# First stage of an encoder trunk handed to its head pairs by per-bank counts instead of a meeting of all engines

## The chip, the cores and the metric

One core of a Trainium2 chip runs the kernel. The metric is device time in microseconds (us) from one launch, the median of several runs. TensorE (PE) multiplies, VectorE (DVE) and ScalarE (ACT) do elementwise work and empty the eight PSUM banks, GpSimd (POOL) does small elementwise work, and SyncE (SP) issues the loads. PEld is TensorE's loading of stationary operands. Each engine works through its own list in order, and semaphores tie the lists together.

## The reference

```
for i in range(DEPTH):                       # DEPTH = 2, x is (1, 512, 1024) float32
    h = rms_norm(x, norm_mix_g[i])
    if i % 2 == 0: mix = rwkv7_time_mix(h, ...)      # layer 0
    else:          mix = mla_mix(h, ...)             # layer 1
    x = x + mix
    x = x + expert_choice_ffn(rms_norm(x, norm_ffn_g[i]), ...)

# rwkv7_time_mix
xx = centred_shift(h) - h
xr, xw, xk, xv, xa, xg = [h + xx * mu[i] for i in range(6)]
r, k, v = xr @ w_r, xk @ w_k, xv @ w_v
g = sigmoid(xg @ g1) @ g2
kk = k * k_k, normalised in each head of 64
for direction in range(2):
    w_log = -softplus(-(w0 + tanh(xw @ w1) @ w2)) - 0.5;  decay = exp(-exp(w_log))
    a = sigmoid(a0 + (xa @ a1) @ a2);  k_d = k * (1 + (a - 1) * k_a)
    y += wkv7_scan(r, decay, k_d, v, -kk, kk * a, reverse=(direction == 1))
    bonus += sum(r * k_d * r_k) * v
out = ((group_norm(y) + bonus) * g) @ w_o
```

Only the start of layer 0 is touched by the change: the norm, the six mixes, the low-rank products and the hand-over to the scans.

## The kernel before

The 512 tokens lie in four tiles of 128 rows, the 1024 features in eight chunks. The **first stage** (functions `start_...`, one for each engine) squares the four row tiles on ScalarE, takes inverse roots on GpSimd (`start_pool`), and makes the normed rows `h_rows` on VectorE (L765). TensorE turns each tile (jobs `tr`, L671) and multiplies it with a band of neighbours for the shift (jobs `dx`, L678); ScalarE and VectorE empty those banks (L728 and `turned`, L770). The vector parameters are turned once (job `cols`, L666 on TensorE, copied by L776). After four `turned` VectorE makes the mixes (L793), on which the low-rank products (L687) and the projections r, k and v of head pair 0 (L548) run on TensorE. `prep_dve` then builds the operands of pair 0, direction 0 and then 1 (its last instruction is L653). The gate's low-rank product is a job `ga` (L687) and four quarters `gb4` (L712), which a further product `gb` adds (L718).

VectorE also makes constant patterns in this stage: `masks_dve` from integers that GpSimd lays down, and `levels_dve`, five level masks of three short instructions each (L479, L481, L484). GpSimd makes two further masks (`masks_pool`).

The **pairs** follow (`pairs_...`): eight head pairs, for each of them masked products of the operands (`across`: jobs LR and MR of both directions, L833), turns (L824, L863), the bonus (L908), five levels of a block inverse (jobs X and U, L853) with the projections of the next pair between them (L548), and a chain over chunks. VectorE masks the products (L1285), GpSimd makes the first blocks from LR (L1237, L1239), VectorE turns them (L1297).

A PSUM bank passes between engines by counts: `Jobs` gives each job its bank and the number of its use, and `full` and `free` semaphores count. The table `pj` is that of the first stage, `rj` that of the pairs, and each began at zero. Between the stages all engines meet: each drains, adds to `arrive` (L385) and waits for `go` (L387); GpSimd waits for them, clears the semaphores of the first stage and lets them go (L393 to L405). The load queue meets too, so the loads for pair 1 are issued behind the meeting (L1378, L1382, L1384).

Of the kernel before, what the change touches and what calls it, by code (L numbers as in the profile page):

```python
# [13 lines left out]
P = 128  # L14
# [12 lines left out]
CH = 64  # L27
# [38 lines left out]
def trunk(nc, a):  # L66
    with ExitStack() as ctx:
# [271 lines left out]
        start_sems = [sq_ready, rstd_ready, h_ready, consts_ready, mix_ready, gate_ready]  # L339
# [115 lines left out]

        def masks_dve(dve):
            nc.vector.memset(in_chunk, 1.0)
            dve.wait_ge(consts_ready, 1)
            nc.vector.tensor_tensor(ii[:, P:2 * P], ii[:, 0:P], jj[:, 0:P], ALU.bitwise_xor)
            dve.drain()  # L460
            nc.vector.memset(in_chunk.rearrange("p (c j) -> p c j", j=CH)[:, :, 0:1], 0.0)
# [5 lines left out]
            xor64 = cx[:, 2 * P:2 * P + CH]  # L467
            for q in half:
                nc.vector.tensor_copy(xor64[q, :], xor[q, q])
                for d in range(2):  # L470
                    nc.vector.tensor_copy(strict_incl[d][q, :, :], wide_mask[q, d, :, q])
            dve.drain()

        def levels_dve(dve):
            xor64 = cx[:, 2 * P:2 * P + CH]
            nc.vector.tensor_scalar(eye, xor64, 1.0, None, ALU.is_lt)
            nc.vector.tensor_scalar(level_mask[:, LEVELS, :], xor64, 2.0, None, ALU.is_lt)
            for n in range(LEVELS):
                nc.vector.tensor_scalar(cx[:, P:P + CH], xor64, float(2 ** (n + 2)), None, ALU.is_lt)  # L479
                dve.drain()  # L480
                nc.vector.scalar_tensor_tensor(level_mask[:, n, :], xor64, float(2 ** (n + 1)), cx[:, P:P + CH],  # L481
                                               ALU.is_ge, ALU.mult)
                dve.drain()
                nc.vector.tensor_tensor(level_mask[:, n, :], level_mask[:, n, :], eye, ALU.add)  # L484
                dve.drain()

# [10 lines left out]

        order = []  # L500
# [24 lines left out]
        rj = Jobs(order + [(("yT", NPAIR), 6)])  # L525
        order = []
        for t in range(NT):
            order += [(("tr", t, i), 2 * (t % 2) + i) for i in range(2)] + [(("dx", t, i), 4 + 2 * (t % 2) + i) for i in range(2)]
            order += [("cols", 4)] if t == 1 else []
        order += [("w", 5), ("a", 6), (("w0", 0), 2), (("a0", 0), 3), (("r", 0), 0), (("k", 0), 1), (("v", 0), 4), (("kn", 0), 7),  # L530
                  (("w1", 0), 2), (("a1", 0), 3), ("ga", 5), ("gb4", 6), ("gb", 7)]
        pj = Jobs(order)
# [9 lines left out]
        def proj_piece(pe, jb, name, u, k):  # L542

            n = {"r": 0, "k": 1, "v": 2}[name]
            if k == 0:
                pe.wait_ge(ld_proj[name], 16 * (u + 2 if jb is rj else 1))
            b = open_job(pe, jb, (name, u)) if k == 0 else ps[jb[(name, u)][0]]
            last = nc.tensor.matmul(b[:, :], w_sl[:, n, k, :], xmix[n][:, k, :], start=(k == 0), stop=(k == ND - 1))  # L548
            if k == ND - 1:
                last.then_inc(full[jb[(name, u)][0]], 1)  # L550

        def prep_pe(pe, piece, jb, u):
# [3 lines left out]
            if piece[0] == "kn":  # L556

                b = open_job(pe, jb, ("kn", u))
                pe.wait_ge(ksq_ready, u + 1)
                nc.tensor.matmul(b[:, :], head_ones, kraw, start=True, stop=True).then_inc(full[jb[("kn", u)][0]], 1)  # L560
# [6 lines left out]
        def prep_act(act, piece, jb, u):  # L567
# [3 lines left out]
            if piece[0] == "k":  # L571
                b = job_full(act, jb, ("k", u))
                act.wait_ge(cols_ready, u + 1)
                nc.scalar.activation(kraw, b[:, :], ACT.Square, scale=pc[:, V_KK:V_KK + 1]).then_inc(ksq_ready, 1)
                nc.scalar.copy(kT, b[:, :]).then_inc(free[jb[("k", u)][0]], 1)
            if piece[0] == "kkn":
                act.wait_ge(knorm_clamped, u + 1)
# [3 lines left out]
            if piece[0] == "wa":  # L581
                d = piece[1]
                act.wait_ge(cols_ready, u + 1)
# [3 lines left out]
            if piece[0] == "cum":  # L587
                act.wait_ge(cum_ready, 2 * u + piece[1] + 1)
# [12 lines left out]
        def prep_dve(dve, piece, jb, u, par):  # L601
# [7 lines left out]
            if piece[0] == "kkn":  # L609
                dve.wait_ge(knorm_root, u + 1)  # L610
                nc.vector.tensor_tensor(kkn, kkn, rk_cols, ALU.mult)
                dve.drain()
# [23 lines left out]
            if piece[0] == "ops" and (0 in piece[2] or 1 in piece[2]):  # L636
                dve.wait_ge(exps_ready, 2 * u + d + 1)
# [23 lines left out]
        def start_pe(pe):  # L661
            for t in range(NT):
# [10 lines left out]
                if t == 0:  # L673
                    pe.wait_ge(consts_ready, 1)
# [6 lines left out]
            pe.wait_ge(ld_lora, 16 * 6)  # L681
# [26 lines left out]
            prep_pe(pe, ("wa", 1), pj, 0)  # L708
            low_rank("ga", g1_sb, 0, P, xmix_g, mix_ready, 5 * ND)
# [4 lines left out]
            last.then_inc(full[pj["gb4"][0]], 1)  # L714
            job_read(pe, pj, "gb4")
            pe.wait_ge(consts_ready, 2)
# [3 lines left out]
        def start_act(act):  # L720
# [16 lines left out]
            nc.scalar.copy(vT, b[:, :])  # L737
            prep_act(act, ("wa", 1), pj, 0)
            prep_act(act, ("cum", 1), pj, 0)
            for name, dst, m in (("ga", gate_a, P), ("gb", gate_b, GATE - P)):  # L740
# [4 lines left out]
                nc.scalar.activation(dst[0:m, :], b[0:m, :], ACT.Tanh, scale=0.5).then_inc(gate_ready, 1)  # L745
# [15 lines left out]
        def start_dve(dve):  # L761
            dve.wait_ge(ld_gain[0], 16)
            for t in range(NT):
# [7 lines left out]

            turned(0)
            masks_dve(dve)
# [6 lines left out]
            levels_dve(dve)  # L780
# [114 lines left out]
        def pairs_pe(pe):  # L895
            for u in range(NPAIR):
# [6 lines left out]
                if u:  # L903
                    pe.wait_ge(operands_ready, 2 * u)
                across(pe, "LR", Bt[0], 0, u)
                across(pe, "LR", Bt[1], 1, u)
                b = open_job(pe, rj, ("bonus", u))
                nc.tensor.matmul(b[:, :], head_ones, rk_cols, start=True, stop=True).then_inc(full[rj[("bonus", u)][0]], 1)  # L908
                if u:
                    job_read(pe, rj, ("v", u - 1))  # L910
                plain = lambda v: (lambda m: v[:, m * P:(m + 1) * P])
                turn(pe, ("vt", u), plain(vT))
                turn_by_heads(pe, 0, u)
# [163 lines left out]
                for n in range(1, NCH):  # L1077
# [8 lines left out]
                    if n == 1:  # L1086
                        pe.wait_ge(ld_gate, (u + 1) * 32)
# [41 lines left out]
        def pairs_act(act):  # L1129
            for u in range(NPAIR):  # L1130
# [146 lines left out]
        def pairs_dve(dve):  # L1277
            for u in range(NPAIR):
# [12 lines left out]
                masked("LR", 1, LRB[1])  # L1291
                b = job_full(dve, rj, ("bonus", u))
# [115 lines left out]
        FIRST_OUT_BANK = 7  # L1408
        ojs += [Jobs([(name, FIRST_OUT_BANK if name == ("out", 0, 0) else bank) for name, bank in order + routing])]
# [89 lines left out]
        def out_act(act, n):  # L1499
# [10 lines left out]
            def scaled(t):  # L1510
                act.wait_ge(h_ready, t + 1)
# [34 lines left out]
        def out_pool(pool, layer):  # L1546
# [11 lines left out]
            def inverse_root(t):  # L1558
                pool.wait_ge(sq_ready, t + 1)
# [72 lines left out]
        def route_dve(dve, layer):  # L1632
            oj = ojs[layer]
            dve.wait_ge(rstd_ready, NT)
# [827 lines left out]
        def _(pool):  # L2462
# [8 lines left out]
            meet_pool(pool, start_sems + prep_sems, everyone)  # L2471
# [13 lines left out]
        def _(pe):  # L2485
            meet(pe, "pe")
            start_pe(pe)
            meet(pe, "pe")
# [12 lines left out]
        def _(act):  # L2501
            meet(act, "act")
            start_act(act)
            meet(act, "act")
# [13 lines left out]
        def _(dve):  # L2518
            meet(dve, "dve")
            start_dve(dve)  # L2520
            meet(dve, "dve")
# [13 lines left out]
        def _(sp):  # L2535
# [12 lines left out]
            for lo, hi in ((0, GATE // 2), (GATE // 2, GATE)):  # L2548
                sp.dma_start(g1_sb[:, :, lo:hi], a["rw_g1"][0].rearrange("(k p) n -> p k n", p=P)[:, :, lo:hi]).then_inc(ld_lora, 16)
# [34 lines left out]
            sp.wait_ge(ld_gate, 16 * 2 * NPAIR)  # L2584
# [58 lines left out]
```

## Time and profile before

| what | value |
|---|---|
| median of 3 runs | 1911.95 us (1909.57 to 1915.86) |
| the profiled execution | 1912.8 us, of which its span (first to last instruction) 1911.0 us |
| busy TensorE, VectorE, ScalarE, GpSimd | 93%, 43%, 29%, 8% of the span |
| mean granted TensorE clock | 0.979 of full |

Times in the rows below are microseconds from the start of the span. A row of the timeline is a run of equal instructions: start, length, engine, line, operation, output and inputs, how many, and in brackets how long the engine had been idle and what ended that. A projection or a mix of one 128x512 chunk is one instruction in the program; a float32 matrix product shows as two records.

### The profile page before, as it was taken

The numbers are of one execution on the slowest core, as the hardware profiler recorded it, in microseconds if no ns is written. First come the engines' busy times: TensorE is split into PE (matmuls) and PEld (weight loads), VectorE is DVE, ScalarE is ACT, GpSimd is POOL, SyncE is SP. The second block draws the span as 40 slices with busy tenths as digits, with TensorE's granted clock in tenths as the row PEclk, the third lists the DMA queues.
The fourth block names the chain that finished last, engine by engine and source line by source line (L and its number), as shares of the span: only waits on it lengthen the run. The fifth ranks groups of instructions, "written<-read, shape, count | busy, mean of one in ns | idle before, by whom it ended". The sixth has DMA issues, their size and how long they took to land.

```text
span 1911.0 us, 40303 instructions
## 1 busy us (share of the span) xinstructions
PE 1768.1 (93%) x17576; PEld 894.3 (47%) x17576; DVE 818.2 (43%) x1562; ACT 559.6 (29%) x1161; POOL 152.8 (8%) x230
## 2 busy tenths in 40 slices
PE   6999999999899599999988998999995999999988
PEld 4455665566555243333333355666543333333333
DVE  7766776766653512222112133777514222122212
ACT  2456555645632201111110123555420111101110
POOL 2101110111010200000000011111120000000000
PEclk9999999999999799999999998999997999999999
DMA  4101101110212999999999952000276999999998
GB/s 130 37 19 37 44 25 35 36 45 25 107 70 93 373 364 427 427 427 427 428 426 428 420 199 111 24 24 25 71 305 249 428 427 427 428 427 428 426 427 345
DMA packets 92184, 459.69 MB, mean 241 GB/s; under 512 B 16997, under 2 KB 50154, under 8 KB 68202
## 3 DMA queue, kind: packets, MB, share of 16 engines
q1 hardware_dynamic: 89994, 449.78, 58.0%
q0 software_dynamic: 2016, 7.34, 1.0%
q8 instruction: 140, 2.29, 0.5%
q14 instruction: 34, 0.28, 0.0%
HBM read 449.23 MB, written 7.86 MB: 239 GB/s over the span
## 4 chain that ended last, share of the span: by engine, by line
PE 68%; DMA 12%; issue 7%; DVE 4%; ACT 3%; SPq 2%; DVEq 1%; POOL 1%; POOLq 1%; another core or an unknown queue 0%; ACTq 0%; PEldq 0%
PE banks L1768 24%; DMA arena<-in_moe_w_down 12%; PE banks L548 9%; PE banks L1790 5%; PE banks L1421 4%; PE banks L853 3%; PE banks L2343 3%; PE banks L2208 2%; PE banks L2368 1%; PE banks L833 1%; SPq L1945 1%; PE banks L2356 1%; PE banks L1736 1%; PE banks L824 1%; SPq L1950 1%
## 5 line engine op out<-in xcount | busy, mean ns | idle before, releaser
L1768 PE MATMUL banks<-arena 128*64 128x512 f32 x2944 | 654.9, 599 | 34.7 <-DMA arena<-in_moe_w_down 22.1
L1768 PEld LDWEIGHTS banks<-arena 128*64 128x64 f32 x2944 | 209.0, 137 | 443.4 <-issue 410.4
L1933 DVE TENSOR_TENSOR arena<-arena,banks 128x512 f32<-128x512 f32 x128 | 88.0, 687 | 284.0 <-PE banks L1790 284.0
L548 PE MATMUL banks<-arena 128*128 128x512 f32 x384 | 192.1, 617 | 6.6 <-ACT arena L586 4.3
L1873 ACT ACTIVATE arena<-banks 128x512 f32<-128x512 f32 x32 | 34.2, 1068 | 395.8 <-PE banks L1768 395.8
L1917 DVE SCALAR_TENSOR_TENSOR arena<-arena,banks 128x512 f32<-128x512 f32 x32 | 34.0, 1064 | 219.5 <-ACT arena L1873 219.5
L853 PEld LDWEIGHTS banks<-arena 64*64 64x64 f32 x5120 | 84.5, 135 | 68.3 <-issue 67.4
L1790 PE MATMUL banks<-arena 128*128 128x512 f32 x256 | 114.7, 598 | 1.5 <-DVE arena L1930 1.5
L1920 DVE SCALAR_TENSOR_TENSOR arena<-arena,small,banks 128x512 f32<-128x512 f32 x32 | 35.6, 1112 | 174.0 <-PE banks L1768 174.0
L853 PE MATMUL banks<-arena 64*64 64x64 f32 x5120 | 95.6, 222 | 12.2 <-ACT arena L1177 5.2
L548 PEld LDWEIGHTS banks<-arena 128*128 128x128 f32 x384 | 64.8, 189 | 56.1 <-issue 48.4
L1421 PE MATMUL banks<-arena 128*128 128x512 f32 x192 | 84.6, 594 | 1.3 <-POOLq L402 1.3
L1888 ACT COPY arena<-banks 64x512 f32<-64x512 f32 x56 | 32.5, 580 | 150.3 <-PE banks L1768 150.0
L1876 ACT COPY arena<-banks 128x512 f32<-128x512 f32 x32 | 19.5, 609 | 192.0 <-PE banks L1817 192.0
L1897 POOL DMA_INDIRECT arena<-out_dram,small x14 | 13.6, 969 | 770.2 <-DVEq L1908 770.2
L1790 PEld LDWEIGHTS banks<-arena 128*128 128x128 f32 x256 | 47.0, 190 | 56.7 <-issue 55.5
L1327 DVE TENSOR_TENSOR arena<-banks,arena 128x512 f32<-128x512 f32 x80 | 51.6, 685 | 34.1 <-PE banks L853 34.1
L2208 PE MATMUL banks<-arena 128*128 128x192 f32 (+1 forms) x320 | 61.7, 347 | 1.1 <-DVE arena L2111 1.1
L2383 ACT ACTIVATE arena<-banks,small 128x512 f32<-128x512 f32 x64 | 49.8, 778 | 41.8 <-DVE small L2419 22.5
L2343 PE MATMUL banks<-arena 96*128 96x512 f32 x128 | 60.4, 617 | 1.6 <-POOLq L402 1.6
L2208 PEld LDWEIGHTS banks<-arena 128*128 128x128 f32 x320 | 55.8, 190 | 10.9 <-issue 6.2
L1177 ACT COPY arena<-banks 64x256 f32<-64x256 f32 x160 | 58.7, 367 | 1.9
(307 smaller groups left out, 2209.1 us busy)
## 6 DMA issues: line engine op xcount, KB each, us to landing
arena<-in_moe_w_gate SPq DMA_DIRECT2D x64, 2048.0 KB, 32.6
arena<-in_moe_w_up SPq DMA_DIRECT2D x64, 2048.0 KB, 35.2
arena<-in_moe_w_down SPq DMA_DIRECT2D x54, 2048.0 KB, 36.5
arena<-in_moe_w_down SPq DMA_DIRECT2D x24, 512.0 KB, 11.6
arena<-in_moe_w_down SPq DMA_DIRECT2D x8, 1024.0 KB, 26.4
arena<-in_x SPq DMA_DIRECT2D x8, 512.0 KB, 7.5
arena<-in_rw_wr SPq DMA_DIRECT2D x8, 512.0 KB, 4.0
arena<-in_rw_wk SPq DMA_DIRECT2D x8, 512.0 KB, 4.2
```

Of the source, the lines that this page charges most:

```text
L548: last = nc.tensor.matmul(b[:, :], w_sl[:, n, k, :], xmix[n][:, k, :], start=(k == 0), stop=(k == ND - 1))
L853: last = nc.tensor.matmul(v[half[p ^ lands(h)], h, token(m)], st(q, h, m), mv(q, h, m), start=True, stop=True)
L1177: last = nc.scalar.copy(own[half[1 - q], 1, :], inverse[half[q], 1, :])
L1327: nc.vector.tensor_tensor(Xm[d].rearrange("p (h m) j -> p h m j", h=2), two_banks(name).rearrange("p h (m j) -> p h m j", j=CH), bc(level_ ...
L1421: last = nc.tensor.matmul(b[:, :], yT[n][:, k, tile(t)], wo_at[n][:, k, z * 512:(z + 1) * 512], start=(k == first and (n, t, z) != (1, 0, ...
L1768: last = nc.tensor.matmul(b[z * CAP:(z + 1) * CAP, :], st[:, k, :], ring[g % RING][:, k, z * 512:(z + 1) * 512], start=(c % 2 == 0 and k = ...
L1790: nc.tensor.matmul(b[:, :], combT[:, t * P:(t + 1) * P], ye[:, z * 512:(z + 1) * 512], start=True, stop=True).then_inc(full[xj[("add", i, ...
L1920: nc.vector.scalar_tensor_tensor(own, own, half_gate[:, e:e + 1], by_row(b[:, :]), ALU.mult, ALU.mult).then_inc(free[4], 1)
L1933: nc.vector.tensor_tensor(xs, xs, b[:, :], ALU.add).then_inc(free[xj[("add", i, j)][0]], 1)
L2208: last = nc.tensor.matmul(b[:, y * width:(y + 1) * width], cT[:, n0 + j, t * P:(t + 1) * P], w[:, j, :], start=(j == 0), stop=(j == n - 1))
L2343: nc.tensor.matmul(b[:, :], qkT[h][0][0:QK, t * P:(t + 1) * P], qkT[h][1][0:QK, :], start=True, stop=True).then_inc(full[aj[("S", u, h, t) ...
L2383: nc.scalar.activation(prob[h][:, t, :], b[:, :], ACT.Exp, bias=nmx[:, n:n + 1], scale=q_scale[u % 2][:, 2 * t + h:2 * t + h + 1], accum_o ...
```

## The change

The meeting of the engines behind the first stage is taken out, on all five engines. What it cleared now counts on: `rj` begins at the counts where `pj` ends, waits on a pair's number use `nth` (one more in the pairs), later waits on the norm's semaphores use an offset `NORMED`, and the gate's loads have their own count. TensorE takes the products LR of direction 0 and the turns of the values ahead of the wait for direction 1, and `gb` behind LR. VectorE takes the scaling of the gates (before L818, L819) into pair 0, ahead of the masks of MR of direction 1. The loads for pair 1 wait for the first stage's own projections. Apart from that, VectorE makes `masks_dve` and two levels ahead of the first normed rows, and the other levels between row tiles; its `turned` are spread between the normed tiles.

```diff
-        rj = Jobs(order + [(("yT", NPAIR), 6)])
+        rj = Jobs(order + [(("yT", NPAIR), 6)], pj.count)
+        nth = lambda jb, u: u + (2 if jb is rj else 1)
...
 def masks_pool(pool):
     nc.gpsimd.iota(ii[:, 0:P], [[0, P]], base=0, channel_multiplier=1)
     nc.gpsimd.iota(jj[:, 0:P], [[1, P]], base=0, channel_multiplier=0)
+    pool.drain().then_inc(consts_ready, 1)
     nc.gpsimd.memset(tw[0], 1.0)
-    pool.drain()
...
 def start_dve(dve):
-    dve.wait_ge(ld_gain[0], 16)
-    for t in range(NT):
+    def normed(t):
+        if t == 0:
+            dve.wait_ge(ld_gain[0], 16)
         dve.wait_ge(rstd_ready, t + 1)
         nc.vector.scalar_tensor_tensor(h_rows[:, t, :], x_sb[:, t, :], rstd4[:, t:t + 1], gain_row,
...
+    masks_dve(dve)
+    level_dve(dve, 0)
+    level_dve(dve, 1)
+    normed(0)
+    triangles_dve(dve)
+    level_dve(dve, 2)
+    normed(1)
+    level_dve(dve, 3)
+    normed(2)
     turned(0)
-    masks_dve(dve)
+    normed(3)
     turned(1)
     b = job_full(dve, pj, "cols")
     nc.vector.tensor_copy(cols, b[:, 0:V_N * ND]).then_inc(free[pj["cols"][0]], 1)
     dve.drain()
     prep_cols(dve, 0)
     turned(2)
-    levels_dve(dve)
+    level_dve(dve, 4)
     turned(3)
...
-    dve.wait_ge(gate_ready, 2)
-    nc.vector.tensor_scalar(gate_a, gate_a, 0.5, 0.5, ALU.mult, ALU.add)
-    nc.vector.tensor_scalar(gate_b[0:GATE - P, :], gate_b[0:GATE - P, :], 0.5, 0.5, ALU.mult, ALU.add)
+
+def gates_dve(dve):
+    for name, v in (("ga", gate_a), ("gb", gate_b[0:GATE - P, :])):
+        job_read(dve, pj, name)
+        nc.vector.tensor_scalar(v, v, 0.5, 0.5, ALU.mult, ALU.add).then_inc(gate_ready, 1)
...
 def pairs_pe(pe):
-                if u:
-                    pe.wait_ge(operands_ready, 2 * u)
+                pe.wait_ge(operands_ready, 2 * u + 1)
                 across(pe, "LR", Bt[0], 0, u)
+                if not u:
+                    gate_quarters_pe(pe)
+                    values_turned()
+                pe.wait_ge(operands_ready, 2 * u + 2)
                 across(pe, "LR", Bt[1], 1, u)
...
 def pairs_dve(dve):
+                else:
+                    gates_dve(dve)
                 masked("MR", 1, MRK[1])
...
-            meet(sp, "sp")
-            pair_loads(sp, 1)
+            for name in "rkv":
+                job_full(sp, pj, (name, 0))
+                projection_load(sp, name, 1)
+            job_full(sp, pj, ("a1", 0))
+            low_rank_loads(sp, 1)
```

VectorE before, behind the four normed tiles of L765. The names are program tiles; `consts_ready` is GpSimd's, `bank_full4` the turned vector parameters:

```order
L770 COPY arena<-banks 128x4x128 [waits bank_full1]
L457 MEMSET arena 128x512
L459 TENSOR_TENSOR arena<-arena 128x128 [waits consts_ready]
L461 MEMSET arena 128x8
L463 CAST arena<-arena 128x128
L466 TENSOR_SCALAR arena<-arena 128x128
L469 COPY arena<-arena 64x64
L471 COPY arena<-arena 64x128 x2
L469 COPY arena<-arena 64x64
L471 COPY arena<-arena 64x128 x2
L770 COPY arena<-banks 128x4x128 [waits bank_full3]
L776 COPY small<-banks 128x120 [waits bank_full4]
```

VectorE in the changed kernel, from the second normed tile (L768) to the third `turned` (L773); the masks and two levels are ahead of the first tile:

```order
L768 SCALAR_TENSOR_TENSOR arena<-arena,small 128x1024 [waits rstd_ready]
L480 TENSOR_SCALAR arena<-arena 128x64
L482 SCALAR_TENSOR_TENSOR arena<-arena 128x64
L485 TENSOR_TENSOR arena<-arena 128x64
L768 SCALAR_TENSOR_TENSOR arena<-arena,small 128x1024 [waits rstd_ready]
L773 COPY arena<-banks 128x4x128 [waits bank_full1]
L768 SCALAR_TENSOR_TENSOR arena<-arena,small 128x1024 [waits rstd_ready]
L773 COPY arena<-banks 128x4x128 [waits bank_full3]
L788 COPY small<-banks 128x120 [waits bank_full4]
L595 COPY small<-small 128x15
L597 TENSOR_SCALAR small<-small 128x4
L773 COPY arena<-banks 128x4x128 [waits bank_full1]
```

Between the last normed tile and the copy of the parameters there is now one `turned`, where there were two of them and the masks.

TensorE before, at the end of the first stage (L712 are the gate's quarters) and into pair 0:

```order
L712 MATMUL banks<-arena 32x512 [waits bank_free6]
L712 MATMUL banks<-arena 32x512 x7
L718 MATMUL banks<-arena 32x512 [waits bank_free7,consts_ready,bank_free6]
L387 ISA [waits go_pe]
L833 MATMUL banks<-arena 64x128 x32
L908 MATMUL banks<-arena 128x512
L824 MATMUL banks<-ident,arena 128x128 x4
L863 MATMUL banks<-ident,arena 64x64 x16
L833 MATMUL banks<-arena 64x128 [waits bank_free3,bank_free2]
```

TensorE in the changed kernel, at the same place (L847 is `across`, L720 `gb`, L838 and L877 the turns, L932 the bonus):

```order
L712 MATMUL banks<-arena 32x512 x7
L847 MATMUL banks<-arena 64x128 [waits bank_free3,bank_free2,operands_ready]
L847 MATMUL banks<-arena 64x128 x15
L720 MATMUL banks<-arena 32x512 [waits bank_free0,consts_ready,bank_free6]
L838 MATMUL banks<-ident,arena 128x128 [waits bank_free1,bank_free4]
L838 MATMUL banks<-ident,arena 128x128 x3
L877 MATMUL banks<-ident,arena 64x64 [waits bank_free6]
L877 MATMUL banks<-ident,arena 64x64 x15
L847 MATMUL banks<-arena 64x128 [waits bank_free5,bank_free4,operands_ready]
L847 MATMUL banks<-arena 64x128 x15
L932 MATMUL banks<-arena 128x512 [waits bank_free0]
L847 MATMUL banks<-arena 64x128 [waits bank_free3,bank_free2]
```

LR of direction 0, `gb` and two turns stand ahead of the wait for direction 1's operands, and no wait for all engines is left.

VectorE in the changed kernel, from the last instruction of `prep_dve` (L652) into pair 0 (before, two gate instructions and the wait `go_dve` stood between it and L596, which is L595 here):

```order
L652 SCALAR_TENSOR_TENSOR arena<-arena,small 128x512
L595 COPY small<-small 128x15
L597 TENSOR_SCALAR small<-small 128x4
L1309 TENSOR_TENSOR arena<-banks,arena 128x4x128 [waits bank_full2]
L1309 TENSOR_TENSOR arena<-banks,arena 128x4x128 [waits bank_full3]
L1309 TENSOR_TENSOR arena<-banks,arena 128x4x128 [waits bank_full4]
L1309 TENSOR_TENSOR arena<-banks,arena 128x4x128 [waits bank_full5]
L1319 TENSOR_TENSOR arena<-banks,arena 128x512 [waits bank_full0,bank_free4]
L1323 STREAM_TRANSPOSE arena<-arena 128x2x256 [waits blocks_ready]
L1309 TENSOR_TENSOR arena<-banks,arena 128x512 [waits bank_full2]
L1309 TENSOR_TENSOR arena<-banks,arena 128x512 [waits bank_full3]
L833 TENSOR_SCALAR arena<-arena 128x512 [waits bank_free5]
```

The last row is the first of the two gate instructions, now behind the masks of MR of direction 0.

## Rows read from the trace of the kernel before

**Rows 1.** Chain of waits that ended last, first 30 us: start, length, what.

```profile
26.46 0.76 DVE arena L793
```

**Rows 2.** Timeline of VectorE, first stage.

```profile
6.82 1.28 DVE L765 SCALAR_TENSOR_TENSOR arena<-arena,small 128x1024 f32<-128x1024 f32 x1 [6.82 <-POOL small L753]
...
14.14 1.28 DVE L765 SCALAR_TENSOR_TENSOR arena<-arena,small 128x1024 f32<-128x1024 f32 x1 [0.78 <-POOL small L753]
...
16.08 0.48 DVE L457 MEMSET arena<- 128x512 f32 x1
...
18.88 0.27 DVE L776 COPY small<-banks 128x120 f32<-128x120 f32 x1
...
20.59 0.19 DVE L479 TENSOR_SCALAR arena<-arena 128x64 f32<-128x64 f32 x1
...
25.28 0.69 DVE L770 COPY arena<-banks 128x512 f32<-128x512 f32 x1 [0.41 <-issue]
...
26.46 15.99 DVE L793 SCALAR_TENSOR_TENSOR arena<-arena,small 128x512 f32<-128x512 f32 x24
```

**Rows 3.** Timeline of TensorE, first stage.

```profile
19.21 2.05 PE L678 MATMUL banks<-arena 128*128 128x128 f32 x16 [2.47 <-DVE small L776]
...
21.97 1.95 PE L678 MATMUL banks<-arena 128*128 128x128 f32 x16
27.36 15.67 PE L687 MATMUL banks<-arena 128*128 128x512 f32 x32 [3.44 <-DVE arena L793]
```

**Rows 4.** Timeline of VectorE, mixes to pair 0.

```profile
43.06 10.69 DVE L793 SCALAR_TENSOR_TENSOR arena<-arena,small 128x512 f32<-128x512 f32 x16 [0.61 <-PE banks L687]
...
60.63 0.69 DVE L607 TENSOR_SCALAR arena<-banks 128x512 f32<-128x512 f32 x1 [0.89 <-PE banks L560]
...
78.63 0.75 DVE L653 SCALAR_TENSOR_TENSOR arena<-arena,small 128x512 f32<-128x512 f32 x1
79.50 0.43 DVE L818 TENSOR_SCALAR arena<-arena 128x512 f32<-128x512 f32 x1
...
82.86 1.29 DVE L1285 TENSOR_TENSOR arena<-banks,arena 128x512 f32<-128x512 f32 x2 [1.46 <-PE banks L833]
...
92.26 0.70 DVE L1297 STREAM_TRANSPOSE arena<-arena 128x512 f32<-128x512 f32 x1
```

**Rows 5.** Timeline of TensorE, end of the first stage and pair 0.

```profile
73.89 1.92 PE L712 MATMUL banks<-arena 128*32 128x512 f32 x16
...
80.83 3.69 PE L833 MATMUL banks<-arena 64*64 64x128 f32 x64 [3.27 <-POOLq L402]
84.45 2.08 PE L908 MATMUL banks<-arena 128*128 128x512 f32 x2
...
95.24 1.95 PE L548 MATMUL banks<-arena 128*128 128x512 f32 x4 [0.28 <-ACT arena L586]
```

**Rows 6.** Stretches: length, busy time by engine, granted clock (PEclk), DMA.

```profile
28.50:30.00 1.50, 1.50 (x3) 0.47 (x3) 1.50 (x4) 0.00 (x0) 0.00 (x0) 0.50 0.00 0
30.00:32.00 2.00, 2.00 (x4) 0.86 (x3) 2.00 (x4) 0.00 (x0) 0.00 (x0) 0.55 0.00 0
...
77.56:80.83 3.27, 0.01 (x1) 0.01 (x1) 2.49 (x6) 0.59 (x1) 0.00 (x0) 0.81 0.00 0
...
86.00:87.00 1.00, 1.00 (x9) 0.51 (x11) 0.43 (x1) 0.00 (x0) 1.00 (x2) 0.79 1.20 296
```

**Rows 7.** Timeline of ScalarE, its last copy of a shift.

```profile
23.96 0.59 ACT L728 COPY arena<-banks 128x512 f32<-128x512 f32 x1 [0.31 <-PE banks L678]
```

**Rows 8.** Timeline of GpSimd: an inverse root's first step, a small sum, a first block.

```profile
5.78 0.19 POOL L751 TENSOR_SCALAR small<-small 128x1 f32<-128x1 f32 x1 [0.21 <-ACT arena L723]
...
14.27 1.27 POOL L755 TENSOR_TENSOR arena<-ident 128x32 f32<-128x32 f32 x1 [0.16 <-issue]
...
84.30 1.26 POOL L1237 TENSOR_TENSOR arena<-arena 128x512 f32<-128x512 f32 x1 [67.49 <-DVE arena L1285]
```

**Rows 9.** Page, the granted TensorE clock in 40 slices, in tenths of full speed.

```profile
PEclk9999999999999799999999998999997999999999
```

More of the change, by code:

```diff
@@ L454, in trunk @@
         half = [slice(n * CH, (n + 1) * CH) for n in range(2)]
+        xor64 = cx[:, 2 * P:2 * P + CH]
         def masks_dve(dve):
             nc.vector.memset(in_chunk, 1.0)
+            dve.drain()
+            nc.vector.memset(in_chunk.rearrange("p (c j) -> p c j", j=CH)[:, :, 0:1], 0.0)
             dve.wait_ge(consts_ready, 1)
@@ L466, in masks_dve, with triangles_dve, level_dve @@
             nc.vector.tensor_scalar(head_ones, xor, float(HEAD), None, ALU.is_lt)
-            xor64 = cx[:, 2 * P:2 * P + CH]
             for q in half:
                 nc.vector.tensor_copy(xor64[q, :], xor[q, q])
+            dve.drain()
+            nc.vector.tensor_scalar(eye, xor64, 1.0, None, ALU.is_lt)
+            nc.vector.tensor_scalar(level_mask[:, LEVELS, :], xor64, 2.0, None, ALU.is_lt)
+        def triangles_dve(dve):
+            dve.wait_ge(consts_ready, 2)
+            for q in half:
                 for d in range(2):
                     nc.vector.tensor_copy(strict_incl[d][q, :, :], wide_mask[q, d, :, q])
+        def level_dve(dve, n):
+            nc.vector.tensor_scalar(cx[:, P:P + CH], xor64, float(2 ** (n + 2)), None, ALU.is_lt)
             dve.drain()
[L474 to L485, printed above, removed]
+            nc.vector.scalar_tensor_tensor(level_mask[:, n, :], xor64, float(2 ** (n + 1)), cx[:, P:P + CH],
+                                           ALU.is_ge, ALU.mult)
+            dve.drain()
+            nc.vector.tensor_tensor(level_mask[:, n, :], level_mask[:, n, :], eye, ALU.add)
+            dve.drain()
         FILL = [("wa", 0), ("k",), ("kn",), ("r",), ("wa", 1)]
@@ L498, in prep_jobs @@
             return [((x, u), PREP_BANK[x]) for x in names or []]
+        order = []
+        for t in range(NT):
+            order += [(("tr", t, i), 2 * (t % 2) + i) for i in range(2)] + [(("dx", t, i), 4 + 2 * (t % 2) + i) for i in range(2)]
+            order += [("cols", 4)] if t == 1 else []
+        order += [("w", 5), ("a", 6), (("w0", 0), 2), (("a0", 0), 3), (("r", 0), 0), (("k", 0), 1), (("v", 0), 4), (("kn", 0), 7),
+                  (("w1", 0), 2), (("a1", 0), 3), ("ga", 5), ("gb4", 6), ("gb", 0)]
+        pj = Jobs(order)
         order = []
@@ L524, in trunk @@
             order += [(("g", u), 6), (("y", 0, u), 0), (("y", 1, u), 1)]
-        rj = Jobs(order + [(("yT", NPAIR), 6)])
-        order = []
-        for t in range(NT):
[L528 to L532, printed above, removed]
+        rj = Jobs(order + [(("yT", NPAIR), 6)], pj.count)
+        nth = lambda jb, u: u + (2 if jb is rj else 1)
         def bc(v, *shape):
@@ L736, in start_act @@
             b = job_full(act, pj, ("v", 0))
-            nc.scalar.copy(vT, b[:, :])
+            nc.scalar.copy(vT, b[:, :]).then_inc(free[pj[("v", 0)][0]], 1)
             prep_act(act, ("wa", 1), pj, 0)
@@ L901, in parts, with values_turned @@
                         part_pe(pe, t, z, k)
-                if u:
-                    pe.wait_ge(operands_ready, 2 * u)
+                plain = lambda v: (lambda m: v[:, m * P:(m + 1) * P])
+                def values_turned():
+                    job_read(pe, *((rj, ("v", u - 1)) if u else (pj, ("v", 0))))
+                    turn(pe, ("vt", u), plain(vT))
+                    turn_by_heads(pe, 0, u)
+                pe.wait_ge(operands_ready, 2 * u + 1)
                 across(pe, "LR", Bt[0], 0, u)
+                if not u:
+                    gate_quarters_pe(pe)
+                    values_turned()
+                pe.wait_ge(operands_ready, 2 * u + 2)
                 across(pe, "LR", Bt[1], 1, u)
@@ L909, in pairs_pe @@
                 if u:
[L910 to L913, printed above, removed]
+                    values_turned()
                 across(pe, "MR", Kt[0], 0, u)
@@ L1086, in pairs_pe @@
                     if n == 1:
-                        pe.wait_ge(ld_gate, (u + 1) * 32)
+                        pe.wait_ge(ld_gate, (u + 2) * 32)
+                        if not u:
+                            pe.wait_ge(gate_ready, 2)
                         b = open_job(pe, rj, ("g", u))
@@ L1291, in pairs_dve @@
                 masked("LR", 1, LRB[1])
+                if not u:
+                    job_read(dve, pj, ("v", 0))
                 b = job_full(dve, rj, ("bonus", u))
@@ L2487, in _ @@
             start_pe(pe)
-            meet(pe, "pe")
             pairs_pe(pe)
@@ L2503, in _ @@
             start_act(act)
-            meet(act, "act")
             pairs_act(act)
```

43 lines of the change are left out of this document (21 added, 22 removed).

## The prediction

> **What bounds the kernel now.** I read the page first, then the chain of waits, then the timelines of the engines over the first 100 us, and last the granted clock in small stretches. The page says that TensorE is busy for nearly the whole span, which says nothing of the first 100 us. The chain of waits says which engine ends last there: at 26.46 it stands on VectorE's mixes [rows 1], so the stage before them is to be read on VectorE.
>
> VectorE idles for the first 6.82 us, and then makes tiles, masks and levels in one list [rows 2]. TensorE stands still twice for it: 2.47 us until the turned parameters are copied (L776 at 18.88), since the next job takes that bank, and 3.44 us until the first mix [rows 2, 3]. From 27.36 to 75.81 TensorE has little idle time; VectorE waits for it by 0.61 and 0.89 us, and ends its last operand at 79.38 [rows 4, 5]. Then come two gate instructions, the meeting, and at 80.83 the first product of pair 0 [rows 4, 5].
>
> The stretches add the clock. It falls to its lower level (1.2 of 2.4 GHz) a little after the pause of 3.44 us and is there from 28.5 to 31.8 at least (1.5 us at 0.50, then 2 us at 0.55). It falls again in the pause before 80.83 (0.81 over 3.27 us) and comes back at 86.4 (0.79 over the microsecond from 86) [rows 6]. So LR took 3.69 us and the bonus 2.08, both at half speed [rows 5].
>
> **The head of the stage (A).** The copy of the parameters moves ahead. It follows the last normed tile (end 14.14 + 1.28 = 15.42) by one `turned` of 0.69 where it waited for two and the masks [rows 2]: 15.4 + 0.7 + 0.3 gives 16.4 in place of 19.15. TensorE's third pair of shift products thus begins at 16.4 and not 19.21, its work from there to the end of the fourth (19.21 to 23.92) takes 4.71, and ends at 21.1 [rows 3]. ScalarE's last copy ended 0.63 behind that [rows 7], so 21.7. The mixes began 0.5 behind the last input of theirs (25.97 to 26.46) [rows 2]: now 22.2, which is 4.25 earlier. The levels no longer stand in between: five took from 20.59 to 24.87, 0.86 each [rows 2], and only one is left there, beside TensorE's fourth tile.
>
> The masks and two levels lie in VectorE's idle 6.82 us. From 16.08 to the copy at 18.88, masks and one `turned` took 2.8, two levels take 1.7: at most 4.5, with four copies of the masks moved behind the first tile. The cover holds unless the opening meeting leaves less than 4.5 of the 6.82. The other levels lie where VectorE waited for inverse roots; a level of 0.86 is a little more than the 0.78 waited ahead of the tile at 14.14 [rows 2].
>
> What can spoil it is GpSimd, which makes its own masks in the same microseconds and had 0.21 us to spare before the first inverse root (5.78) [rows 8]. Its sum of 128x32 at 14.27 took 1.27, as long as its 128x512 sum at 84.30 (1.26), while VectorE's tile ran from 14.14 to 15.42 [rows 2, 8]: it seems to have waited for VectorE. The Trainium skill says this in "SBUF — State Buffer", "Who interferes with whom": VectorE and GpSimd share a port pair, and a VectorE instruction with two SBUF inputs shuts out GpSimd's reads for its whole length, or the other way round; these rows agree. Bounds for the first tile: no delay, or 1.8 (VectorE's 4.5 less the idle time that it has around them, wholly in turn with GpSimd). Most of VectorE's instructions here are 0.2 us long, so I take a delay near the lower end: A is 3.9, between 2.5 (part of the delay is hidden while TensorE waits for the parameters) and 4.25.
>
> **The middle (B).** TensorE's pause before the mixes shrinks from 3.44 to about 2.0 (21.1 to 23.1). After the pause of 2.47 the clock did not fall: 16 shift records took 2.05, against 1.95 without a pause [rows 3]. So I let the clock stay up. That saves 3.3 us at half speed, 1.65 us of TensorE's 15.67 [rows 3, 6]. VectorE gets what it waited for TensorE, 0.61 + 0.89 = 1.5 [rows 4], less 0.1 that ScalarE then holds. B is 1.4, between 0 (the clock falls as before) and 1.65.
>
> **The hand-over (C).** From VectorE's 79.38 on, in the old times. TensorE finishes the gate's quarters at 75.81 [rows 5]; LR of direction 0, `gb` and two turns (some 3 us, at most half of them in the 3.69 of LR at half speed) now fill its wait, so it is ready when direction 1's operands are. VectorE had its new columns 0.57 behind the release (idle from 81.4, release at 80.83) [rows 4, 5], so masks of LR direction 0 begin at 80.05 and not 82.86, and end at 81.3 (1.29 for two) [rows 4]. GpSimd's two steps of 1.26 and their drain [rows 8] end at 84.0. VectorE meanwhile masks direction 1 and the bonus; then it turns the block (0.70), masks MR of direction 0 (1.29), scales the gates (0.43 + 0.41), masks MR of direction 1 (1.29) and turns the second block (0.70) [rows 4]: 84.7, 86.0, 86.8, 88.05, 88.7. The second turn stood at 92.26 before. TensorE's X of direction 1 (0.6, an estimate from LR's 64 records in 3.69 at half speed) ends at 89.3, and the first k product follows, which began at 95.24 [rows 5]. C is 5.9. In it are the two gate instructions, the meeting (0.6) and the half-speed stretch: half of 3.69 + 2.08 is 2.9. TensorE's own list (LR, bonus, MR, turns at full speed from 79.5) ends at about 87, ahead of VectorE. Lower bound 3.0, if the clock falls all the same; upper 6.5, if the gates are hidden.
>
> **At nothing.** The loads of pair 1 go out some 25 to 40 us sooner, into idle queues; if they waited for a PSUM count too long, what would be late is the k product at 89.3, but what they wait for is done before 70. The extra waits in later stages are on counts long reached. From pair 0 on I take everything as shifted: the experts' loads follow the pairs in the load queue.
>
> Sum: 3.9 + 1.4 + 5.9 = 11.2. The profiled execution took 1912.8, its span 1911.0; it is 0.85 above the median. 1912.8 less 11.2 is 1901.6, and on the median 1900.8. I say **1901**. The bounds add to 5.5 and 12.4: 1906.5 and 1899.6.
>
> **The rivals.**
> *The port.* GpSimd and VectorE hold each other up, in the first microseconds (A 2.5) and where the gates meet GpSimd's second block (C 5.2, the gates 0.7 later): 9.1, so 1903. For it, the 1.27 us of GpSimd's small sum; against it, that no instruction here is that long. The Trainium skill's rule in "SBUF — State Buffer", "Who interferes with whom" (whoever starts first keeps the pair for the instruction) is this case.
> *The clock falls anyway*, at both places: B 0, C 3.0, 6.9 in all, 1905. For it, both falls in the trace; against it, the 2.47 us pause without one, and pauses of 2 and 1 us now.
> *The meeting was a shadow.* If GpSimd's blocks and ScalarE's moves set the distance from VectorE's first mask to the k product (82.86 to 95.24), it stays 12.4, and C is only the 2.8 by which the first mask moves: 8.1, so 1904. Against it: VectorE waited 1.46 for TensorE there, at half speed.
> *Slower.* Two slices of the span, the 14th and the 31st, show a granted clock of 0.7 [rows 9]; such a slice (47.8 us) has some 28 us at half speed, which cost up to 14 where TensorE has work. Were one more slice to fall like that because the pauses of a later stage lie otherwise, the time would be 3 above before: 1915. It decides from 22 us of added half speed on. For it, that such slices exist; against it, that the later stages keep their order of work, so that their pauses shift as they are.
>
> **How the numbers follow.** Forecast 0.58, port 0.14, shadow 0.12, clock 0.10, slower 0.04, and 0.02 for a change that merely breaks even. The range goes from 1897 (upper bound and the spread of the runs shown, 6 us) to 1907 (lower bound). A measurement here can tell about 0.3%, 5.7 us, from no change. The forecast, the port, most of the shadow case and two thirds of the clock case are beyond it: faster 0.85, same 0.11, slower 0.04.
>
> **What would show it.** In the changed profile: the parameters' copy near 16.4, the first mix near 22.5, the clock up from there to pair 0, no wait of VectorE for the a product, the last operand near 74, the first k product of pair 1 near 84, and all later stages 11 us earlier. It is wrong if the first normed tile ends well behind 8.1, if the clock falls between 23 and 80, or if the experts' loads start 11 us earlier but their stage ends no sooner.

## The result and the profile after

The changed kernel takes 1901.95 us (median of 5 runs, 1901.57 to 1904.00) against 1911.95 for the kernel before (5 runs in the same comparison): a ratio of 0.9949 with a 95% interval of 0.9937 to 0.9960. It is faster by 10.0 us, where 11 were forecast; the span of the profiled execution went from 1911.0 to 1900.2.

The timeline of VectorE after the change answers to [rows 2] and [rows 4]. Lines moved: the normed tile is L768, the copy of the parameters L788, the mixes L805, the last operand L652, the gates L833, the turn of a block L1323.

```profile
7.02 1.28 DVE L768 SCALAR_TENSOR_TENSOR arena<-arena,small 128x1024 f32<-128x1024 f32 x1 [0.60 <-POOL small L755]
...
16.45 0.28 DVE L788 COPY small<-banks 128x120 f32<-128x120 f32 x1
...
22.95 26.59 DVE L805 SCALAR_TENSOR_TENSOR arena<-arena,small 128x512 f32<-128x512 f32 x40
...
55.68 0.69 DVE L606 TENSOR_SCALAR arena<-banks 128x512 f32<-128x512 f32 x1 [0.28 <-PE banks L559]
...
73.69 0.75 DVE L652 SCALAR_TENSOR_TENSOR arena<-arena,small 128x512 f32<-128x512 f32 x1
...
81.08 1.42 DVE L833 TENSOR_SCALAR arena<-arena 128x512 f32<-128x512 f32 x2
...
83.63 0.69 DVE L1323 STREAM_TRANSPOSE arena<-arena 128x512 f32<-128x512 f32 x1
```

The masks lie in the idle time ahead of the first normed tile, which starts 0.20 later than before. The first mix stands at 22.95 and not 26.46. The 40 mixes run without a break, where before VectorE stopped behind 24 of them for 0.61. The last operand stands at 73.69 and not 78.63. The two gate instructions take 1.42 from the start of the first to the end of the second. Before it was 0.75, from 79.50 [rows 4] to the end of this row:

```profile
79.84 0.41 DVE L819 TENSOR_SCALAR arena<-arena 32x512 f32<-32x512 f32 x1
```

The timeline of TensorE, after, which answers to [rows 3] and [rows 5]:

```profile
10.12 3.51 PE L677 MATMUL banks<-arena 128*128 128x128 f32 x16
...
17.11 1.95 PE L677 MATMUL banks<-arena 128*128 128x128 f32 x16
...
23.84 13.97 PE L686 MATMUL banks<-arena 128*128 128x512 f32 x32 [2.12 <-DVE arena L805]
...
74.53 1.10 PE L847 MATMUL banks<-arena 64*64 64x128 f32 x32 [0.43 <-DVEq L653]
75.56 1.12 PE L932 MATMUL banks<-arena 128*128 128x512 f32 x2
...
84.57 0.69 PE L867 MATMUL banks<-arena 64*64 64x64 f32 x32 [0.68 <-DVE arena L1323]
85.20 1.98 PE L547 MATMUL banks<-arena 128*128 128x512 f32 x4
```

The third pair of shift products (17.11) no longer waits for the parameters. The pause ahead of the low-rank products is 2.12, and they take 13.97 and not 15.67. The bonus takes 1.12 and not 2.08. The first k product of pair 1 starts at 85.20 and not 95.24.

From these rows the three terms can be measured one after another. A, the first mix: 26.46 less 22.95, 3.51. B, from the first mix to the last operand: 52.17 before, 50.74 after, 1.43. C, from the last operand to the k product: 16.61 before, 11.51 after, 5.10. They add to 10.04. The load queue shows later that the shift is kept: a load of v's weights, first before and then after the change, is issued 10.01 earlier.

```profile
146.51 0.38 SPq L1378 DMA_DIRECT2D arena<-in_rw_wv  x1
```

```profile
136.50 0.38 SPq L1406 DMA_DIRECT2D arena<-in_rw_wv  x1
```

The experts' first load of gate weights is issued at 600.7 and not 611.9, their last at 1807.7 and not 1818.7. The remaining 0.8 of the span (10.8) is less than the runs of one kernel differ by.

### The profile page after: what moved, and what is told of

It is laid out like the page before. It is cut to its first block and busy times, and to the rows that moved or that the text cites. A ratio compares the mean times of both kernels' runs of the same rounds, so it can differ in the third digit from the quotient of the medians.

```text
span 1900.2 us, 40294 instructions
## 1 busy us (share of the span) xinstructions
PE 1766.5 (93%) x17576; PEld 894.0 (47%) x17576; DVE 819.4 (43%) x1562; ACT 559.9 (29%) x1161; POOL 152.7 (8%) x230
```

## The experiments

### 1. Only the masks early, the meeting kept

The kernel before with the changed kernel's masks, levels, tiles and `turned`, in its order and its writing, and with the signal of GpSimd's integers that the early masks need; nothing else moves.

```diff
 def start_dve(dve):
+    masks_dve(dve)
+    level_dve(dve, 0)
+    level_dve(dve, 1)
...
     turned(0)
-    masks_dve(dve)
...
     meet(dve, "dve")
```

> The kernel before with the patterns moved ahead of the normed rows and nothing else; the meeting stays. Theory (three parts that add): A and B come in full, the first mix near 23, the last operand near 73.7, TensorE's first k product of pair 1 near 90.3 in place of 95.24, and the time 4.9 us below before. Rival (the parts hang together, and what the head gains is waited away at the meeting): first mix near 23, but the k product within 1 us of 95.24 and the time as before.

Measured: 1906.09, ratio 0.9977 (0.9965 to 0.9988). First mix at 22.56, last operand at 73.30. Its TensorE:

```profile
23.46 13.97 PE L686 MATMUL banks<-arena 128*128 128x512 f32 x32 [2.12 <-DVE arena L802]
...
75.50 3.69 PE L842 MATMUL banks<-arena 64*64 64x128 f32 x64 [3.27 <-POOLq L402]
...
89.80 1.96 PE L547 MATMUL banks<-arena 128*128 128x512 f32 x4 [0.28 <-ACT arena L585]
```

A is 3.90 here, B 1.43, and the k product stands 5.44 ahead of 95.24. Behind the meeting's 3.27 us LR takes 3.69, as before. So A and B need nothing of the meeting's removal. The ten runs lie between 1903.29 and 1912.80.

### 2. Only the meeting removed, the masks in their old places

The changed kernel, with the masks and levels back where they stood.

```diff
 def start_dve(dve):
-    masks_dve(dve)
-    level_dve(dve, 0)
...
+    for t in range(NT):
+        normed(t)
+    turned(0)
+    masks_dve(dve)
+    triangles_dve(dve)
+    turned(1)
```

> The changed kernel with the patterns where they were (masks behind the first turned tile, all levels behind the third); no meeting. Theory: only C comes, the first mix stays at 26.5, TensorE pauses 3.4 us before it and its clock falls behind that pause, the k product near 90.1, the time 5.1 us below before. Rival (the meeting was a shadow, C is only the 2.8 us by which VectorE's first mask of pair 0 moves): the k product near 92.4, the time 2.8 us below before.

Measured: 1907.51, ratio 0.9980 (0.9971 to 0.9990). TensorE:

```profile
19.84 2.93 PE L677 MATMUL banks<-arena 128*128 128x128 f32 x16 [2.35 <-DVE small L782]
22.56 1.85 PE L670 MATMUL banks<-ident,arena 128*128 128x128 f32 x8
...
28.31 13.97 PE L686 MATMUL banks<-arena 128*128 128x512 f32 x32 [2.11 <-DVE arena L800]
...
89.64 1.98 PE L547 MATMUL banks<-arena 128*128 128x512 f32 x4
```

The k product is 5.60 earlier, and the last operand (78.16) 0.47, so C alone is 5.13, as in the changed kernel (5.10). Two things in the first stage were not expected. The masks, as the changed kernel writes them, take 0.63 longer in the old place, from 16.08 to a `turned` at 18.90 and not 18.27, so that the third pair of shift products starts 0.63 later (19.84 for 19.21). And behind the pause of 2.35 the clock fell: these products took 2.93 for 1.95 (the granted clock from 20 to 22 us is 0.70). The first mix came at 27.41, 0.95 later than before. By the low-rank products the clock was back, and from the first mix to the last operand it is 50.75: the 1.42 of B came here too, though only C was expected. So the forecast of 5.1 for the k product came near (5.60) by two errors that nearly cancel. In the kernel before, a pause of 2.47 at the same place cost no speed [rows 3].

### 3. The pause ahead of the mixes filled, nothing else changed

The kernel before with 24 transposes, which nothing reads, in TensorE's pause ahead of the low-rank products.

```diff
+            b = open_job(pe, pj, "w")
+            for n in range(24):
+                nc.tensor.transpose(b[:, 0:P], h_rows[:, NT - 1, 0:P], ident[:, :])
             pe.wait_ge(ld_lora, 16 * 6)
```

> The kernel before, with 24 more transposes of 128 columns on TensorE in its pause ahead of the first mix, whose results are not read. Theory (B is the clock): the first mix stays at 26.5, the granted clock stays up, 16 low-rank products take 14.0 in place of 15.67, VectorE's last operand comes 1.4 earlier, and the time is 1.4 us below before. Rival (the clock costs TensorE alone, VectorE sets the pace): the products are faster, the last operand stays where it was, and the time is as before.

Measured: 1911.54, ratio 1.0000 (0.9991 to 1.0010). TensorE:

```profile
19.20 2.51 PE L678 MATMUL banks<-arena 128*128 128x128 f32 x16 [1.82 <-DVE small L779]
...
25.40 2.78 PE L683 MATMUL banks<-ident,arena 128*128 128x128 f32 x24
28.02 13.90 PE L690 MATMUL banks<-arena 128*128 128x512 f32 x32
...
94.22 1.95 PE L548 MATMUL banks<-arena 128*128 128x512 f32 x4 [0.28 <-ACT arena L586]
```

With the pause gone the low-rank products take 13.90, and from the first mix (26.78) to the last operand (77.53) it is 50.75, not 52.17: B is 1.42 by this means alone. The k product is 1.02 earlier; most of what is missing went into the first mix, 0.32 later. The time, forecast 1.4 below, does not show it: 1 us lies inside the interval, and the profiled execution (1915.06) was the slowest of the ten. From its k product to the end of the span it took 1819.1, where it was 1815.8 before, 1815.0 in the changed kernel and 1812.7 in experiment 1, with no edit there. So the times decide nothing here; the trace does.

### 4. The two gate instructions later

The changed kernel with the gates behind the masks of the first X product, where GpSimd's blocks are done.

```diff
-                else:
-                    gates_dve(dve)
                 masked("MR", 1, MRK[1])
...
+                    if lv == 0 and not u:
+                        gates_dve(dve)
```

> The changed kernel with the two gate instructions moved behind the masks of the first X products, where GpSimd is idle. Theory (the gates took 1.42 because they met GpSimd's second block): they take 0.8 there, the second turned block comes 1.4 earlier, and TensorE's first k product 0.7 earlier (84.5, then ScalarE's copy of the decay sets it); the time is 0.7 us below the changed kernel. Rival (the 1.42 is what these two instructions cost there anyway, or TensorE's order sets the k product): 1.4 in the new place too, the k product within 0.2 of 85.2.

Measured: 1900.88, ratio to the kernel before 0.9940 (0.9923 to 0.9957). First GpSimd in the changed kernel, beside the gates there (81.08 to 82.50); then VectorE and TensorE with the gates moved:

```profile
80.61 1.27 POOL L1263 TENSOR_TENSOR arena<-arena 128x512 f32<-128x512 f32 x1
```

```profile
82.11 0.69 DVE L1323 STREAM_TRANSPOSE arena<-arena 128x512 f32<-128x512 f32 x1
...
85.01 0.74 DVE L833 TENSOR_SCALAR arena<-arena 128x512 f32<-128x512 f32 x2
```

```profile
84.48 1.96 PE L547 MATMUL banks<-arena 128*128 128x512 f32 x4 [0.28 <-ACT arena L585]
```

Away from GpSimd the two instructions take 0.74, and from the last operand (73.54) to the k product it is 10.94, not 11.51. The second turn comes 1.37 earlier after the last operand than in the changed kernel, since both instructions have left its path; of that only 0.57 reaches the k product, which now waits for ScalarE. The 0.57 shows in the trace only: the intervals of the two kernels' ratios overlap. The Trainium skill states in "SBUF — State Buffer", "Who interferes with whom", that VectorE's `tensor_scalar` can enter a mode in which it needs the port pair that GpSimd reads and writes by, and that whoever issues first holds it for its instruction. The trace agrees: 1.42 us beside an instruction of GpSimd that started before and ends at 81.88, 0.74 without one.

### 5. TensorE's early products put back

The changed kernel, but TensorE waits for both directions' operands ahead of LR, as before, and turns the values behind the bonus.

```diff
-                pe.wait_ge(operands_ready, 2 * u + 1)
-                across(pe, "LR", Bt[0], 0, u)
                 if not u:
                     gate_quarters_pe(pe)
-                    values_turned()
                 pe.wait_ge(operands_ready, 2 * u + 2)
+                across(pe, "LR", Bt[0], 0, u)
                 across(pe, "LR", Bt[1], 1, u)
...
-                if u:
-                    values_turned()
+                values_turned()
```

> The changed kernel, in which TensorE waits for the operands of both directions before its first product of pair 0, makes the gate's last product ahead of that wait and the turns of the values behind the bonus, as before. Theory (the early products hide, but only LR of direction 0 is on VectorE's path): the first masks 0.5 later, the k product near 85.7, the clock up, the time 0.5 us above the changed kernel. Rival (the early products are what keeps the clock up at the hand-over): the clock falls behind TensorE's pause of some 2 us, LR takes near 3.7, the k product near 88 and the time 3 us above the changed kernel.

Measured: 1904.32, ratio 0.9958 (0.9944 to 0.9973). TensorE:

```profile
24.11 15.67 PE L686 MATMUL banks<-arena 128*128 128x512 f32 x32 [2.12 <-DVE arena L805]
...
76.22 1.98 PE L847 MATMUL banks<-arena 64*64 64x128 f32 x64 [1.91 <-DVEq L653]
...
87.96 1.96 PE L547 MATMUL banks<-arena 128*128 128x512 f32 x4 [0.28 <-ACT arena L585]
```

From the last operand (75.39) to the k product it is 12.57, not 11.51: the early products are worth 1.06. Without a meeting but with TensorE's old order C would thus be 4.04. The clock stayed up in the 1.91 us ahead of LR (64 records in 1.98). It fell earlier, and that was not expected: behind the same pause of 2.12 as in the changed kernel, the low-rank products took 15.67, and from the first mix (23.21) to the last operand it was 52.18. The k product near 88 is the rival's number, but by the 1.06 and this fall, not by a fall at the hand-over.

### 6. TensorE warmed from the start, the gates later

Experiment 4, and ahead of everything 28 transposes of the identity, which nothing reads.

```diff
 def start_pe(pe):
+    for n in range(28):
+        nc.tensor.transpose(ps[7][:, 0:P], ident[:, :], ident[:, :])
```

> The changed kernel with the gates moved as in e1_gates_later, and with 28 transposes of the identity on TensorE from the opening meeting on, whose results are not read, so that TensorE is at work before the first normed tile. Theory (in the first tiles TensorE ran at half speed, and A lost 0.4 us to that): the first 8 transposes take 1.04 in place of 1.97 and the first shift products 1.95 in place of 3.51, the third shift products begin at 16.8 in place of 17.11, the first mix comes 0.3 earlier, and the time is 1.0 us below the changed kernel. Rival (VectorE's tiles and the parameters' copy set the third shift products anyway): the early work is faster, the first mix stays within 0.1 of 22.95, the time 0.7 us below the changed kernel.

Measured: 1904.11, ratio 0.9951 (0.9934 to 0.9968). TensorE:

```profile
1.94 5.62 PE L662 MATMUL banks<-ident 128*128 128x128 f32 x28 [1.94 <-POOLq L392]
8.35 1.09 PE L672 MATMUL banks<-ident,arena 128*128 128x128 f32 x8 [0.79 <-DVE arena L770]
9.28 1.95 PE L679 MATMUL banks<-arena 128*128 128x128 f32 x16
...
16.38 2.05 PE L679 MATMUL banks<-arena 128*128 128x128 f32 x16 [1.13 <-DVE small L790]
...
23.21 15.67 PE L688 MATMUL banks<-arena 128*128 128x512 f32 x32 [2.12 <-DVE arena L807]
```

The first products run at full speed (8 transposes in 1.09 for 1.97, the first shift products in 1.95 for 3.51). TensorE then waits 1.13 for the parameters, and the first mix stands at 22.31, 0.64 earlier than in the changed kernel; experiment 8 has it at 22.32 without this edit, so the 0.64 is not shown to be the warming's. And again the clock fell behind a pause of 2.12, which took the 1.4 of B back. The time, forecast 1.0 below the changed kernel, came 2.2 above it in the median (four runs from 1900.16 to 1905.05). The profiled execution, whose span is 3.1 longer than the changed kernel's, has its k product at 85.43, only 0.23 later: the rest lies behind it. The stretches, first of this kernel, then of the changed one (length, busy time by engine, granted clock, DMA):

```profile
25.00:26.00 1.00, 1.00 (x2) 0.34 (x1) 1.00 (x3) 0.00 (x0) 0.00 (x0) 0.50 0.00 0
...
27.00:28.00 1.00, 1.00 (x4) 0.52 (x3) 1.00 (x3) 0.00 (x0) 0.00 (x0) 0.87 0.00 0
```

```profile
25.00:26.00 1.00, 1.00 (x3) 0.38 (x2) 1.00 (x3) 0.00 (x0) 0.00 (x0) 1.00 0.00 0
...
27.00:28.00 1.00, 1.00 (x4) 0.50 (x3) 1.00 (x3) 0.00 (x0) 0.00 (x0) 1.00 0.00 0
```

### 7. The gates later, and the pause filled

Experiment 4, with 14 transposes in the pause of 2.12, written as in experiment 3.

> The changed kernel with the two gate subtractions behind the masks of the first product, and 14 transposes of the first rows (nothing reads them) in TensorE's pause ahead of the first mix. If the pause is what lets the granted clock fall at times, the low-rank products take 13.9 us after a wait well under 2.1 us, the last operand comes 51.0 us or less after the first mix, and no granted clock is below 1.00 between 24 and 30 us; the time is that of the kernel with the gates later alone, 1900 to 1901 us, and no run of it lies in the upper group near 1904. If something else makes it fall, the low-rank products can again take 15.7 us with the short wait, and the time spreads as before, 1900 to 1905.

Measured: 1902.01, ratio 0.9950 (0.9937 to 0.9964), runs from 1900.31 to 1906.26. TensorE:

```profile
22.03 1.69 PE L682 MATMUL banks<-ident,arena 128*128 128x128 f32 x14
24.33 13.97 PE L689 MATMUL banks<-arena 128*128 128x512 f32 x32 [0.60 <-DVE arena L808]
...
85.10 1.96 PE L547 MATMUL banks<-arena 128*128 128x512 f32 x4 [0.27 <-ACT arena L585]
```

The clock stays at 1.00 from 16 to 32 us, the mixes take 50.73 (23.43 to 74.16), the hand-over 10.94. That is what the filled pause was to do; but its runs spread as before, with one at 1906.26. If the clock held in that one too, which this profile of another execution can't show, the clock here is not what makes the highest times. The first mix (23.43) came 0.63 later than in experiment 4, behind first shift products of 3.62 us.

### 8. The changed kernel again

The same kernel, without an edit.

> The changed kernel itself once more. If an equal pause of 2.1 us lets the clock fall in some executions and not in others, this execution may show either: low-rank products of 13.97 us with 1.00 granted, or of 15.67 us with 0.50 at 25 to 27 us and the last operand 1.4 to 1.7 us later against the first mix; its timed runs spread over some 3 us, 1900.5 to 1904. If the clock holds here always and the extra products of the other kernels are what made it fall, the low-rank products take 13.97 us and the runs stay within 1901 to 1903.

Measured: 1901.21, ratio 0.9949 (0.9936 to 0.9962), runs from 1900.70 to 1905.90; the profiled one had a span of 1899.1. TensorE:

```profile
10.11 2.75 PE L677 MATMUL banks<-arena 128*128 128x128 f32 x16
...
23.21 13.97 PE L686 MATMUL banks<-arena 128*128 128x512 f32 x32 [2.12 <-DVE arena L805]
...
84.55 1.98 PE L547 MATMUL banks<-arena 128*128 128x512 f32 x4
```

The clock held. A is 4.14 here (first mix at 22.32): the first shift products took 2.75 and not 3.51, and the second rows of x were there 0.39 earlier (ScalarE squares them from 7.89, from 8.28 in the first profile). B is 1.44 and C 5.11. Sum 10.69. The low-rank products start at 23.21, to the hundredth as in experiment 6, behind the same pause, and there the clock fell.

## Why the prediction was right

**A, the head: forecast 3.9, measured 3.51 and 4.14 in two executions.** The cover of the idle time held: the first tile came 0.2 late, not 1.8. The sum put the end of the parameters' copy at 16.4; it ended at 16.73, since the second to fourth tiles came 0.44 to 0.50 late. They waited for x: ScalarE's second square starts 0.43 later, first before and then after the change.

```profile
7.85 1.06 ACT L723 ACTIVATE arena<-arena 128x1024 f32<-128x1024 f32 x1 [2.33 <-DMA arena<-in_x]
```

```profile
8.28 1.06 ACT L725 ACTIVATE arena<-arena 128x1024 f32<-128x1024 f32 x1 [2.45 <-DMA arena<-in_x]
```

What the prediction missed besides is on TensorE. It took TensorE to be ready at 16.4, but its early products ran at half speed for longer than before (3.51 for 16 records, 2.62 there), and it came to the third pair at 17.11. The prediction took 0.35 off for the port. That the size fits is luck: where x came as early as before (experiment 8), the fourth tile is 0.11 late and A is 4.14. With TensorE warm (experiment 6) the first mix stands 4.15 ahead, near the upper bound of 4.25, and TensorE waits for VectorE's copy of the parameters.

**B, the middle: forecast 1.4, measured 1.43.** The mechanism holds: with the clock up, the low-rank products take 13.97, VectorE no longer stops for 0.61 behind 24 mixes, and waits 0.28 and not 0.89 for the later product. Experiment 3 gets the same 1.42 in the kernel before by filling the pause and nothing else. But the step that gave it too sure a footing was "After the pause of 2.47 the clock did not fall ... So I let the clock stay up." Of seven profiles with a pause of 2.11 or 2.12 us here, the clock held in five (the changed kernel twice, experiments 1, 2 and 4) and fell in two (5 and 6). The pause makes it possible that the clock stays up, not certain. B is 1.4 or 0, execution by execution, and that it was 1.4 in the execution profiled for the result is in part luck.

**C, the hand-over: forecast 5.9, measured 5.10.** The masks, GpSimd's blocks and the first turn came within 0.25 of the places worked out, counted from the last operand. The mis-sized term is the gates: put at 0.43 + 0.41, they took 1.42 beside GpSimd, which is the second half of the rival *port*; in experiment 4 they take 0.74. Another 0.28 lies between the second turn's end and the k product, where X of direction 1 starts 0.25 behind the turn. The half-speed stretch that the prediction counted inside C is gone as it said: LR and the bonus take half their time. That it makes 2.9 of C is argued and not shown: no run kept the meeting and filled TensorE's wait.

**The rivals.** *Port*: its place at the gates is right, its place in the first microseconds is not. Its C of 5.2 is nearer to the 5.10 than the forecast's 5.9, its A of 2.5 is not. *The clock falls anyway*: not at the hand-over, in any kernel without the meeting; at the low-rank products in two of them. *The meeting was a shadow*: out, since C alone is 5.13 in experiment 2, and the distance from VectorE's first mask to the k product shrank from 12.4 to 10.1 (75.10 to 85.20). *Slower*: out; the page's slices of the granted clock read the same as [rows 9] to the digit.

```profile
PEclk9999999999999799999999998999997999999999
```

The parts alone are faster by 5.8 us (experiment 1) and 4.3 (experiment 2) in the medians, 10.1 together, against 10.0 for the whole. This fit proves little: by the ratios it is 4.4 and 3.8, each with about 2 us of interval, against 9.8, and experiment 2 holds B a second time and a late first mix. The traces are the better proof that the parts add: 3.90 and 1.43 of experiment 1 with 5.13 of experiment 2 make 10.46, against 10.04 and 10.69 in the two profiles of the changed kernel.

Not settled: what decides, behind equal pauses, whether the clock falls; no run here tells it apart. No version beat the changed kernel by more than the intervals: with the gates later 0.9940 against 0.9949.

## What to carry to other kernels

A meeting of all engines can cost more than its semaphores: here 4.0 us with TensorE's order kept (experiment 5), and TensorE's wait of 3.27 us at it was followed by 5.8 us of products at half speed, which the wait of 1.91 us without it was not. Counts that go on across the stage also let work on early operands fill the wait, which made it 5.1 us. Constant patterns belong where their engine waits for its first data, and the gain is the delay that they put on the one job that others wait for, here a copy of 0.28 us. An instruction moved to a "free" place can stretch there: look at what the neighbour on the shared port does in that microsecond.

## What was not expected of the hardware

- The same pause of TensorE, 2.12 us, led to a granted clock of 0.50 from 25 us in experiment 6 and to 1.00 in experiment 8, with the next product at 23.21 in both.
- Shorter pauses can cost speed where longer ones do not: 1.82 us in experiment 3 (then 2.51 for 1.95) and 2.35 in experiment 2 (2.93), against 2.47 in the kernel before (2.05) [rows 3].
- The recorded clock is 1.00 from 3 to 12 us in all these profiles, and yet, in all but experiment 6, 8 transposes take 1.97 there and 1.04 later, and the first shift products take from 2.62 to 3.62, though TensorE's list is the same up to there. The first mix stands at 22.32 behind 2.75 (experiment 8) and at 23.43 behind 3.62 (experiment 7).
